# A hybrid decoder layer in fp32 high/low halves: from 512 moving weight columns to 128x128 stationary weight blocks

## The chip, the cores and the metric

The kernel runs on the 8 cores of one Trainium2 chip. Every core runs the same program on its own tokens and reads all weights itself. The time of a run is the device time of the slowest core, in microseconds (us); lower is better. Three runs of the kernel before are shown, and one more execution was profiled. TensorE (PE) has a granted clock of two levels, 2.4 and 1.2 GHz; the profile gives it as a share (1.00 and 0.50).

## The reference, cut to what matters

One layer on 528 prompt tokens (16 meta and 512 prompt) and 8 x 8 new tokens. Everything is fp32.

```python
u = rmsnorm(h, norm_mix_g[l])
z = u @ w_in[l]                       # 2048 -> q 1024 | k 256 | v 256 | xr 1024 | gr 1024
attn, k_buf, v_buf = attend(q, k, v, l)            # window of 128, sinks, relative bias
xc, conv_new = causal_conv(xr, conv_prev, conv_w[l], conv_b[l])
hr, lru_new = rg_lru(xc, pos, lru_prev, ...)       # a recurrence over all tokens
rec = (hr * jax.nn.gelu(gr.astype(jnp.float32))).astype(h.dtype)
mixed = jnp.concatenate([rmsnorm(attn.reshape(B, T, ATTN_W), attn_out_g[l]),
                         rmsnorm(rec, rec_out_g[l])], axis=-1)
h = h + mixed @ w_out[l]                           # 2048 x 2048
hid = jnp.square(jax.nn.relu(rmsnorm(h, norm_mlp_g[l]) @ w_up[l]))   # 2048 -> 8192
h = h + hid @ w_down[l]                            # 8192 -> 2048
y = rmsnorm(h, final_norm_g)
```

## The kernel before, in words

Each core owns 64 prompt tokens and the 8 new tokens of one sequence, OWN = 72. Only the recurrent branch needs more: its input xr is computed on each core for all tokens up to its own (T = 536 columns).

**Slabs.** All weights are cut into 172 slabs of 128 x 2048 fp32 (1 MB), read in the order in which they are used: 8 of xr, one for each recurrent block of 128 channels, with 4 of kv, 8 of q and 8 of gr between them (`ORDER`); then 8 of att and 8 of rec (the two halves of w_out), 64 of up, 64 of down. SP issues the loads into a ring of places (9, later 12, 16 and 18, taken over from memory that comes free); `slab_load` waits until the slab that had the place is used.

**High and low halves.** PE multiplies in fp32r, so each operand is split: ACT writes w_hi = round(w) (`high`, L746, three buffers), DVE writes w_lo = w - w_hi over the raw slab (`low`, L976). The activations are split too, and three products are summed: w_hi x_hi, w_hi x_lo, w_lo x_hi.

**PE.** In `rows` (L507) the tokens are stationary and the weights move:

```python
for j in range(KS):                   # 4 slices of 512 columns
    for x in (hi, lo) if w is wh else (hi,):
        ins = nc.tensor.matmul(ps[0:t1 - t0, bank, :], x[:, k0 + j, t0:t1], w[:, j * CB:(j + 1) * CB], ...)
```

That is 12 matmuls a slab, each with a load of 128x72 (the tokens) ahead and 512 weight columns moving; the result is token-major (72 rows x 512 channels). kv has two token groups, of 128 and 72, so 24 matmuls. In `xr` (L490) the weight block of 128x128 is stationary and the tokens move in two halves of 268 columns: 96 matmuls a slab, result channel-major. An fp32r or f32 matmul always brings its own load.

**Between the stages.** Token-major results have to be turned before they can be stationary again: `turn_rows` (L600), four transposes for 512 channels, for q, the gelu branch, h and each of the 16 groups of hid. Since the result has one row per token, the factor of an rmsnorm is a per-row scalar and is applied when the matmul's result is taken out of PSUM (L1230 for att and rec, L1258 for up). `spread_gain` (L695) spreads the final gain over the rows by eight matmul instructions with a single row. The recurrence of block n (ACT: tanh, exp, sqrt; DVE: taps, decay, scan; `gates`, L568, on PE) is spread between the slabs of block n + 1; the last one lies in the att slabs, its squares are summed on POOL (L958 to L961), and `mixed_sums` (L660) gives the norm. ACT and DVE have the work of each stage written out in order, `high(s + 3)` and `low(s + 3)` once a slab.

Of the kernel before, what the change touches and what calls it, by code (L numbers as in the profile page):

```python
# [13 lines left out]
CORES = 8  # L24
P = 128
# [31 lines left out]


# [4 lines left out]
S_OUT = TP + HIST  # L63

# [10 lines left out]
KS = SLAB // CB  # L75
BETWEEN = [["kv"] * 4, ["q"] * 4, ["q"] * 4, ["gr"] * 2, ["gr"] * 2, ["gr"] * 2, ["gr"] * 2, []]
# [7 lines left out]
N_UP = D_FF // CB  # L84
N_OUT = D_MODEL // CB
S_ATT = len(ORDER)
S_REC = S_ATT + N_OUT * HEADS // KS
S_UP = S_REC + N_OUT * NB // KS
S_DOWN = S_UP + N_UP * KT // KS
SLABS = S_DOWN + N_OUT * HT // KS  # L90

RING, FROM_ATT, ONCE, FROM_REC = 9, 3, 4, 2
PLACES = RING + FROM_ATT + ONCE + FROM_REC

S_FROM_ATT = X_SLAB[5] + 2 + RING
S_ONCE = S_ATT - 1 + RING + FROM_ATT
S_FROM_REC = S_ONCE + ONCE + 5
JOINS = {S_FROM_ATT + i: RING + i for i in range(FROM_ATT)}  # L100
JOINS.update({S_ONCE + i: RING + FROM_ATT + i for i in range(ONCE)})
JOINS.update({S_FROM_REC + i: RING + FROM_ATT + ONCE + i for i in range(FROM_REC)})

ONCE_AFTER = {S_ONCE + i: a for i, a in enumerate((1, 2, 2, 3))}
IS_ONCE = range(RING + FROM_ATT, RING + FROM_ATT + ONCE)

HI_RING = 3

GAIN_BANKS = [0, 1, 4, 5]
Y_ACT = 896  # L110

XG = 2

X_DVE = [1, 3, 5, 7, 9, 11, 13]

S_START = 4

SQ_POOL = 12


def x_by_act(k):

    return k + 1 - sum(i <= k for i in X_DVE)


def slabs_ahead(n):

    return list(range(X_SLAB[n] + (2 if n else S_START), X_SLAB[n + 1] + 2))


def _places():

    place, before = [], []
    nxt = 0
    for s in range(SLABS):
        if s < RING or s in JOINS:
            place.append(JOINS.get(s, s))
            before.append(None)
        else:
            while place[nxt] in IS_ONCE:  # L140
                nxt += 1
            place.append(place[nxt])
            before.append(nxt)
            nxt += 1
    return place, before
# [6 lines left out]
         ("g_att", HEADS), ("g_rec", NB), ("g_mlp", KT), ("sink_p", PAIRS), ("sink_s", 1), ("h0", NB * HIST),  # L152
         ("hist", NB * HIST)]
# [8 lines left out]
def _groups():  # L162

    out = []
    for name in ("kv", "q", "gr"):
        slabs = [i for i, k in enumerate(ORDER) if k == name]
        per = KT // KS
        out += [(name, slabs[i:i + per]) for i in range(0, len(slabs), per)]
    for name, first, count, per in (("att", S_ATT, N_OUT, 2), ("rec", S_REC, N_OUT, 2), ("up", S_UP, N_UP, KT // KS),
                                    ("down", S_DOWN, N_OUT, HT // KS)):  # L170
        out += [(name, list(range(first + i * per, first + (i + 1) * per))) for i in range(count)]
    return out

# [3 lines left out]
G_KV, G_Q, G_GR, G_ATT, G_REC, G_UP, G_DOWN = (next(i for i, g in enumerate(GROUPS) if g[0] == n)  # L177
                                               for n in ("kv", "q", "gr", "att", "rec", "up", "down"))
# [14 lines left out]
def hymba_core(nc, weights, x_t, x_own, params, consts, rel_bias, onehot, gy_mask, key_mask, force, w_gates, cache_kt,  # L193
               cache_v, cache_k_rows, cache_v_rows, g_fin, y, kv_prev_o, kv_own_o, conv_o, lru_o, keep_k, keep_v):
# [16 lines left out]


    X_BYTES = KT * T * 4
    reg_x = region(2 * X_BYTES)
    x_hi = sb("x_hi", [KT, T], F32R, reg_x)
    x_lo = sb("x_lo", [KT, T], F32R, reg_x + X_BYTES)
    x_raw = sb("x_raw", [KT, T], F32, reg_x + X_BYTES)

    def part(at, limit):
        at = [at]  # L220

        def take(name, shape, dt=F32):
# [7 lines left out]
    GROUP = KS * T * 4  # L230
    once_at = [reg_x, reg_x + GROUP, reg_x + X_BYTES + GROUP, reg_x + X_BYTES + 2 * GROUP]
    h = sb("h", [D_MODEL], F32, reg_x + X_BYTES)
    assert SLAB * 4 <= GROUP and D_MODEL * 4 <= GROUP
    HID_BYTES = HT * OWN * 4
    hid_hi = sb("hid_hi", [HT, OWN], F32R, reg_x)
    hid_lo = sb("hid_lo", [HT, OWN], F32R, reg_x + X_BYTES + GROUP)
    others = part(reg_x + HID_BYTES, reg_x + X_BYTES)
    u_hi = others("u_hi", [KT, OWN], F32R)
    u_lo = others("u_lo", [KT, OWN], F32R)
    hid_tm = others("hid_tm", [2, CB])  # L240
    u_f = others("u_f", [2, KS, OWN])
    reg_rec = reg_x + X_BYTES + GROUP + HID_BYTES
    others = part(reg_rec, reg_x + 2 * X_BYTES)
    rec = others("rec", [NB, OWN])
    rec_hi = others("rec_hi", [NB, OWN], F32R)
    rec_f = others("rec_f", [NB, OWN])
    rec_lo = sb("rec_lo", [NB, OWN], F32R, reg_rec + 2 * NB * OWN * 4)

    w_hi = [small(f"w_hi{i}", [SLAB], F32R) for i in range(HI_RING)]
    place_at = [region(SLAB * 4) for _ in range(RING)]  # L250
# [3 lines left out]
    REC_BYTES = 7 * LB + 2 * 2 * P * 4  # L254
    reg_l = region(REC_BYTES)
    assert REC_BYTES >= FROM_REC * SLAB * 4
# [4 lines left out]
    t_e = sb("t_e", [LT], F32, reg_l + 4 * LB)  # L261

    hs = xp[:, HIST:CONV_IN]
    forced = sb("forced", [LT], F32, reg_l + 5 * LB)
    rb = sb("rb", [T], F32, reg_l + 6 * LB)
    gate_w = sb("gate_w", [2, 2, P], F32, reg_l + 7 * LB)
    nx_var = sb("nx_var", [T], F32, reg_l + 4 * LB)
    nx_root = sb("nx_root", [T], F32, reg_l + 3 * LB)
    nx_a = sb("nx_a", [T], F32, reg_l + 2 * LB)


    ATT_BYTES = 4 * (NKEY * (2 * PAIRS + 1) + 2 * NKEY_S + 2 * KV * P * 3 + KV * (WINDOW + OWN) + HEADS * OWN
                     + KV * 4 * P + 2 * ROWS_S)
# [106 lines left out]
    def turn_bank(i):  # L380
        return 2 + i % 2
# [6 lines left out]
    def r_of(name, rows=OWN):  # L388
        return nrm[0:rows, NRM[name], 2:3]
# [1017 lines left out]
```

## Time and profile before

| | before |
|---|---|
| median of 3 runs (lowest to highest) | 651.39 us (649.47 to 651.54) |
| the profiled execution: time, span of its slowest core | 650.16 us, 648.4 us |
| granted clock, mean of that core | 0.976 |
| PE matmuls, busy | 3013, 611.9 us (94%) |
| PE loads (PEld), busy | 3013, 415.4 us (64%) |
| DVE, ACT, POOL busy | 543.6, 436.9, 35.3 us |
| of it L976 (low), L746 (high), x172 each | 391.7 us, 327.7 us |
| moved by DMA, mean rate | 190.01 MB, 293 GB/s |

Matmuls are pipelined, and their ends in the record are modelled: the distance between two starts says what one costs, its own duration does not. PEld is the load of the stationary operand, which runs beside a matmul. The granted clock is given as a mean of a stretch.

### The profile page before, as it was taken

The numbers are of one execution on the slowest core, as the hardware profiler recorded it, in microseconds if no ns is written. First come the engines' busy times: TensorE is split into PE (matmuls) and PEld (weight loads), VectorE is DVE, ScalarE is ACT, GpSimd is POOL, SyncE is SP. The second block draws the span as 40 slices with busy tenths as digits, with TensorE's granted clock in tenths as the row PEclk, the third lists the DMA queues.
The fourth block names the chain that finished last, engine by engine and source line by source line (L and its number), as shares of the span: only waits on it lengthen the run. The fifth ranks groups of instructions, "written<-read, shape, count | busy, mean of one in ns | idle before, by whom it ended". The sixth has DMA issues, their size and how long they took to land.

```text
span 648.4 us, 7661 instructions; the slowest of 8 cores (645.4 to 648.4 us)
## 1 busy us (share of the span) xinstructions
PE 611.9 (94%) x3013; PEld 415.4 (64%) x3013; DVE 543.6 (84%) x496; ACT 436.9 (67%) x373; POOL 35.3 (5%) x23
## 2 busy tenths in 40 slices
PE   0699999999999978999999999999999999999994
PEld 0686977988798744666666666666656666666652
DVE  6999679797769899989889898898876888888774
ACT  5824686595658664877777777777756767766663
POOL 3800000000010016000000000000000000000000
PEclk9799999999999997999999999999999999999998
DMA  8959859855377979699999999999999999999991
GB/s 230 333 137 320 270 160 275 301 201 203 130 268 255 350 263 331 208 327 347 329 345 347 336 335 330 336 352 343 336 338 334 340 348 342 335 338 337 338 336 40
DMA packets 31173, 190.01 MB, mean 293 GB/s; under 512 B 3705, under 2 KB 6497, under 8 KB 9049
## 3 DMA queue, kind: packets, MB, share of 16 engines
q1 hardware_dynamic: 30190, 188.49, 86.7%
q10 hardware_dynamic: 948, 1.04, 0.6%
q8 instruction: 24, 0.39, 0.2%
q14 instruction: 11, 0.09, 0.1%
HBM read 187.96 MB, written 1.80 MB: 293 GB/s over the span
## 4 chain that ended last, share of the span: by engine, by line
PE 73%; DVE 11%; DMA 7%; ACT 4%; issue 2%; POOL 1%; POOLq 1%; SPq 0%; DVEq 0%; ACTq 0%
PE ps L507 60%; PE ps L490 8%; DMA w_raw<-weights 7%; DVE w_lo L976 4%; PE ps L568 2%; ACT w_hi L746 1%; DVE x_lo L1020 1%; POOL rec L960 1%; PE ps L600 1%; DVE xp L1086 1%; POOLq L1393 1%; DVE x_hi L1015 1%; DVE xc L1062 1%; ACT L787 1%; PE ps L695 1%
## 5 line engine op out<-in xcount | busy, mean ns | idle before, releaser
L976 DVE TENSOR_TENSOR w_lo<-w_raw,w_hi 128x2048 fp32r<-128x2048 f32 x172 | 391.7, 2288 | 55.3 <-ACT w_hi L746 54.7
L746 ACT ACTIVATE w_hi<-w_raw 128x2048 fp32r<-128x2048 f32 x172 | 327.7, 1915 | 112.0 <-PE ps L507 83.1
L507 PE MATMUL ps<-w_hi,hid_lo 128*72 128x512 f32 x256 | 101.5, 397 | 0.0
L507 PE MATMUL ps<-w_hi,hid_hi 128*72 128x512 f32 x256 | 101.2, 395 | 0.1
L507 PE MATMUL ps<-w_hi,u_hi 128*72 128x512 f32 x256 | 101.3, 396 | 0.0
L507 PE MATMUL ps<-w_hi,u_lo 128*72 128x512 f32 x256 | 100.3, 392 | 0.0
L490 PE MATMUL ps<-x_hi,w_hi 128*128 128x268 f32 x256 | 56.6, 304 | 19.7 <-ACT w_hi L746 14.6
L507 PE MATMUL ps<-w_lo,hid_hi 128*72 128x512 f32 x256 | 69.9, 395 | 0.7 <-DVE w_lo L976 0.6
L507 PE MATMUL ps<-w_lo,u_hi 128*72 128x512 f32 x256 | 69.6, 393 | 0.0
L490 PEld LDWEIGHTS ps<-x_hi,w_hi 128*128 128x128 f32 x256 | 42.3, 198 | 21.7 <-ACT w_hi L746 14.6
L490 PE MATMUL ps<-x_lo,w_hi 128*128 128x268 f32 x256 | 54.5, 296 | 0.0
L507 PEld LDWEIGHTS ps<-w_lo,hid_hi 128*72 128x72 f32 x256 | 35.8, 142 | 25.7 <-DVE w_lo L976 3.8
L507 PEld LDWEIGHTS ps<-w_hi,hid_hi 128*72 128x72 f32 x256 | 36.2, 142 | 24.6 <-issue 2.5
L507 PEld LDWEIGHTS ps<-w_hi,hid_lo 128*72 128x72 f32 x256 | 36.4, 142 | 23.0 <-issue 0.6
L507 PEld LDWEIGHTS ps<-w_lo,u_hi 128*72 128x72 f32 x256 | 36.2, 141 | 22.9
L507 PEld LDWEIGHTS ps<-w_hi,u_hi 128*72 128x72 f32 x256 | 36.2, 141 | 21.5
L507 PEld LDWEIGHTS ps<-w_hi,u_lo 128*72 128x72 f32 x256 | 36.2, 141 | 21.4
L490 PEld LDWEIGHTS ps<-x_lo,w_hi 128*128 128x128 f32 x256 | 42.2, 199 | 0.0
L507 PE MATMUL ps<-w_hi,x_hi 128*72 128x512 f32 (+1 forms) x96 | 39.4, 411 | 0.0
L507 PE MATMUL ps<-w_hi,x_lo 128*72 128x512 f32 (+1 forms) x96 | 38.5, 401 | 0.0
L490 PE MATMUL ps<-x_hi,w_lo 128*128 128x268 f32 x256 | 38.2, 293 | 0.0
L490 PEld LDWEIGHTS ps<-x_hi,w_lo 128*128 128x128 f32 x256 | 35.1, 196 | 0.0
(203 smaller groups left out, 569.1 us busy)
## 6 DMA issues: line engine op xcount, KB each, us to landing
w_raw<-weights SPq DMA_DIRECT2D x172, 1024.0 KB, 16.5
x_raw<-x_t SPq DMA_DIRECT2D x8, 536.0 KB, 12.7
gate_w<-w_gates ACTq DMA_DIRECT2D x6, 128.0 KB, 6.7
h<-x_own SPq DMA_DIRECT2D x1, 576.0 KB
gy_dram<-gy SPq DMA_DIRECT2D x1, 512.0 KB
bias_p<-gy_dram SPq DMA_DIRECT2D x8, 48.0 KB
y<-h SPq DMA_DIRECT2D x1, 324.0 KB
forced<-force SPq DMA_DIRECT2D x1, 269.5 KB, 20.1
```

Of the source, the lines that this page charges most:

```text
L490: ins = nc.tensor.matmul(ps[:, half, 0:HALF], w[:, k * P:(k + 1) * P], x[:, k, half * HALF:(half + 1) * HALF], start=k == 0 and x is x_hi ...
L507: ins = nc.tensor.matmul(ps[0:t1 - t0, bank, :], x[:, k0 + j, t0:t1], w[:, j * CB:(j + 1) * CB], start=first and j == 0 and w is wh and x ...
L568: ins = nc.tensor.matmul(ps[:, 2 + 2 * gi + c, 0:w], gate_w[:, n % 2, gi, :], xc[:, c * LH:c * LH + w], start=True, stop=True)
L600: ins = nc.tensor.transpose(ps[:, bank, j * OWN:(j + 1) * OWN], src[0:OWN, j * P:(j + 1) * P], ident[0:OWN, 0:OWN])
L695: ins = nc.tensor.matmul(ps[0:OWN, GAIN_BANKS[j], :], ones[0:1, 0:OWN], gain[0:1, j * CB:(j + 1) * CB], start=True, stop=True)
L746: A(w_hi[s % HI_RING][:, :], w_raw[PLACE[s]][:, :], ACT.Copy).then_inc(hi_ready, 1)
L787: ins = A(dst[:, c * LH:c * LH + w], ps[:, b + c, 0:w], ACT.Tanh, bias=half_b[:, gi, n:n + 1], scale=0.5)
L960: step(nc.gpsimd.tensor_tensor(t[:, 0:w, :], t[:, 0:w, :], t[:, w:2 * w, :], ALU.add))
L976: v.tensor_tensor(w_lo[p][:, :], w_raw[p][:, :], w_hi[s % HI_RING][:, :].bitcast(F32), ALU.subtract).then_inc(lo_ready, 1)
L1015: v.tensor_scalar(x_hi[:, k, :], x_raw[:, k, :], col("g_mix", k), None, ALU.mult).then_inc(xhi_dve, 1)
L1020: v.scalar_tensor_tensor(x_lo[:, k, :], x_raw[:, k, :], col("g_mix", k), x_hi[:, k, :].bitcast(F32), ALU.mult, ALU.subtract).then_inc(xlo_ ...
L1062: ins = v.scalar_tensor_tensor(xc[:, :], xp[:, j:j + LT], col("conv_w", n + j * NB), xc[:, :], ALU.mult, ALU.add)
```

## The change

All stages but kv, attention and gates now have weight blocks of 128x128 stationary. The tokens' high and low halves lie side by side and move together: 2 x 72 columns over a w_hi block, 72 over a w_lo block. A slab is 16 blocks, so it takes 16 + 16 matmuls. `tile_slabs` and `pair_slabs` cut the weights so that a slab of q, gr or up holds the 16 input blocks of one output tile of 128 channels, one of att or rec 8 input blocks of two output tiles, one of down the 16 output tiles of one hid tile. Results are channel-major, so `turn_rows` and `spread_gain` go. The sum over w_hi x_lo lands beside the rest and is added when it is taken out.

In that layout the factor of a norm differs from column to column. att and rec are scaled ahead of their matmuls (`mix_scale`), q and gr on POOL, hid on DVE; sums of squares are spread over all partitions by f32 matmuls with a stationary block of ones (h_sums, mixed_sums, y_sums). Up and down slabs alternate, down two behind, with hid in a ring of four tiles and the 16 output tiles in six PSUM banks from down's first slab to its last. The ring has 10 places and 8 more from x. In front, x is split by ACT and DVE first and squared afterwards, with two reductions on DVE in place of POOL's adds. The mask `forced` shrinks to 11 columns of the parameters.

```diff
-RING, FROM_ATT, ONCE, FROM_REC = 9, 3, 4, 2
-PLACES = RING + FROM_ATT + ONCE + FROM_REC
+LAG = 2
+LATE = []
+for _j in range(HT + LAG):
+    LATE += [("up", _j)] * (_j < HT) + [("down", _j - LAG)] * (_j >= LAG)
+HID_RING = LAG + 2
+RING, FROM_X = 10, 8
+PLACES = RING + FROM_X
...
-        def rows(s, k0, outs, first, last):
-            wh, wl = w_hi[s % HI_RING], w_lo[PLACE[s]]
-            pe.wait_ge(hi_ready, s + 1)
-            for w in (wh, wl):
-                if w is wl:
-                    low_ready(s)
-                for bank, hi, lo, t0, t1 in outs:
-                    for j in range(KS):
-                        for x in (hi, lo) if w is wh else (hi,):
-                            ins = nc.tensor.matmul(ps[0:t1 - t0, bank, :], x[:, k0 + j, t0:t1], w[:, j * CB:(j + 1) * CB],
...
+        def tiles(s, outs, both, first, last):
+            pe.wait_ge(hi_ready, s + 1)
+            for place, pairs in outs:
+                for b, k in pairs:
+                    ins = mm(place, w_hi[s % HI_RING][:, b * P:(b + 1) * P], both(k), start=first, stop=False,
+                             skip_group_check=True)
+                    first = False
+            ins.then_inc(hi_used, 1)
+            pe.wait_ge(lo_ready, s + 1)
+            for place, pairs in outs:
+                for b, k in pairs:
+                    ins = mm(place[:, 0, :], w_lo[PLACE[s]][:, b * P:(b + 1) * P], both(k)[:, 0, :], start=False,
+                             stop=last and (b, k) == pairs[-1], skip_group_check=True)
+            ins.then_inc(slab_used, 1)
...
+            elif name in ("att", "rec"):
+                pe.wait_ge(mix_lo_ready, which + 1)
...
+                if j == 0:
+                    pe.wait_ge(u_lo_ready, N_MIX)
+                tiles(s, [(halves(bank, 0)[:, 0, :, :], every)], lambda k: u_s[:, :, k, :], True, True)
+
+        def down(s, j):
+            pe.wait_ge(hi_ready, s + 1)
+            pe.wait_ge(hid_lo_ready, j + 1)
...
             if s >= HI_RING:
-                act.wait_ge(slab_used, s - HI_RING + 1)
+                act.wait_ge(hi_used, s - HI_RING + 1)
+                act.wait_ge(lo_ready, s - HI_RING + 1)
             A(w_hi[s % HI_RING][:, :], w_raw[PLACE[s]][:, :], ACT.Copy).then_inc(hi_ready, 1)
...
+        def mix_scale(i):
+            step(bc_rsqrt(i + 1, r_mix[:, i, :]))
+            f = mix[i][1][:, :, :]
+            v.tensor_tensor(f, f, over_tiles(r_mix[:, i, :], NB), ALU.mult).then_inc(mix_scaled, 1)
...
+            if kind == "up":
+                dve.wait_ge(slab_used, s + 1)
...
+                step(v.tensor_copy(z, sums[:, 0, 1, :]))
+                v.tensor_tensor(z, sums[:, 0, 0, :], z, ALU.add).then_inc(taken, 1)
+                v.scalar_tensor_tensor(a, z, 0.0, r_mlp[:, :], ALU.max, ALU.mult).then_inc(hid_ready, 1)
+                step(v.tensor_tensor(f, a, a, ALU.mult))
+            low(s + HI_RING)
+            if kind == "up":
+                dve.wait_ge(hid_hi_ready, j + 1)
+                v.tensor_tensor(hid_s[:, j % HID_RING, 1, :], f, hid_s[:, j % HID_RING, 0, :].bitcast(F32), ALU.subtract)\
+                    .then_inc(hid_lo_ready, 1)
...
+    def tile_slabs(w):
+        return w.reshape(KT, P, -1, P).transpose(2, 1, 0, 3).reshape(-1, P, SLAB)
```

## Rows read from the trace of the kernel before

**Rows 1.** The page, the span in 40 slices of 16.2 us: granted clock and transfer rate.
```profile
PEclk9799999999999997999999999999999999999998
GB/s 230 333 137 320 270 160 275 301 201 203 130 268 255 350 263 331 208 327 347 329 345 347 336 335 330 336 352 343 336 338 334 340 348 342 335 338 337 338 336 40
```

**Rows 2.** The chain of waits: start us, us, what; whole span, some of its pieces.
```profile
27.38 1.84 DVE x_lo L1020
...
30.74 0.79 DVE x_lo L1020
...
64.79 11.87 PE ps L490 x96
...
239.87 3.14 POOL rec L958
...
253.99 0.29 PE ps L660 x2
...
392.21 0.26 PE ps L600 x4
392.47 11.09 PE ps L507 x48
...
598.49 32.90 DMA w_raw<-weights
...
639.68 0.69 DVE h L1269
...
643.34 0.46 DVEq L1393
```

**Rows 3.** Groups of instructions: operation, shapes, count, busy us, mean ns.
```profile
L976 DVE TENSOR_TENSOR w_lo<-w_raw,w_hi 128x2048 fp32r<-128x2048 f32 x172 | 391.7, 2288 | 55.3 <-ACT w_hi L746 54.7
L746 ACT ACTIVATE w_hi<-w_raw 128x2048 fp32r<-128x2048 f32 x172 | 327.7, 1915 | 112.0 <-PE ps L507 83.1
...
L1108 DVE TENSOR_REDUCE stat<-probs 128x4 f32<-128x768 f32 x1 | 1.0, 953 | 0.0
```

**Rows 4.** Timeline: start us, us; end of the last xr, and an up slab.
```profile
213.32 0.40 PE L507 MATMUL ps<-w_hi,o_hi 128*72 128x512 f32 x1
...
403.88 0.39 PE L507 MATMUL ps<-w_hi,u_lo 128*72 128x512 f32 x1
403.89 0.14 PEld L507 LDWEIGHTS ps<-w_hi,u_hi 128*72 128x72 f32 x1
404.11 0.40 PE L507 MATMUL ps<-w_hi,u_hi 128*72 128x512 f32 x1
```

**Rows 5.** Timeline: loads of 128 columns, one alone and two in a row.
```profile
38.43 0.19 PEld L507 LDWEIGHTS ps<-w_hi,x_lo 128*128 128x128 f32 x1
...
174.65 0.30 PEld L649 LDWEIGHTS ps<-pt_s,cv 128*128 128x128 f32 x2 [0.33 <-issue]
```

**Rows 6.** Stretches: from:to, length, busy us of PE, PEld, DVE, ACT, POOL, granted clock, DMA.
```profile
172.20:176.00 3.80, 3.80 (x18) 2.27 (x17) 2.74 (x7) 3.20 (x3) 0.00 (x0) 1.00 0.87 343
176.40:179.80 3.40, 3.40 (x10) 1.95 (x9) 3.40 (x2) 1.43 (x3) 0.00 (x0) 0.51 0.39 152
...
238.60:241.20 2.60, 0.50 (x3) 0.02 (x1) 2.57 (x4) 1.37 (x2) 1.33 (x1) 1.00 0.18 50
241.30:248.00 6.70, 5.65 (x13) 2.94 (x14) 6.70 (x5) 4.72 (x3) 6.54 (x3) 0.50 1.00 334
...
479.80:483.40 3.60, 3.60 (x10) 1.05 (x9) 2.84 (x2) 1.91 (x1) 0.00 (x0) 1.00 1.01 339
483.70:487.10 3.40, 3.40 (x10) 1.89 (x9) 0.75 (x1) 0.00 (x0) 0.00 (x0) 0.50 1.00 328
```

**Rows 7.** Timeline at the lower clock: loads of the first xr, matmuls of 512 columns.
```profile
24.34 0.50 PEld L490 LDWEIGHTS ps<-x_hi,w_hi 128*128 128x128 f32 x2 [1.04 <-issue]
24.73 0.56 PEld L490 LDWEIGHTS ps<-x_lo,w_hi 128*128 128x128 f32 x2
...
484.43 0.63 PE L507 MATMUL ps<-w_hi,hid_lo 128*72 128x512 f32 x1
484.86 0.63 PE L507 MATMUL ps<-w_hi,hid_hi 128*72 128x512 f32 x1
```

More of the change, by code:

```diff
@@ L162, in _groups @@
 def _groups():
-    out = []
-    for name in ("kv", "q", "gr"):
+    out = [("kv", [i for i, k in enumerate(ORDER) if k == "kv"])]
+    for name in ("q", "gr"):
         slabs = [i for i, k in enumerate(ORDER) if k == name]
[L167 to L171, printed above, removed]
+        out += [(name, slabs[i:i + KT2]) for i in range(0, len(slabs), KT2)]
+    out += [("att", [S_ATT + i]) for i in range(N_MIX)]
+    out += [("rec", [S_REC + i]) for i in range(N_MIX)]
+    out += [("up", [S_UP + i]) for i, (kind, _) in enumerate(LATE) if kind == "up"]
     return out
@@ L468, in _, with xr_block @@
     def _(pe):
-        def low_ready(s):
-            pe.wait_ge(lo_ready, s + 1)
+        mm = nc.tensor.matmul
+        def xr_block(s, k, part_hi, first, last):
+            lhs = (w_hi[s % HI_RING] if part_hi else w_lo[PLACE[s]])[:, k * P:(k + 1) * P]
+            for a in (0, 1) if part_hi else (0,):
+                for half in range(2):
+                    ins = mm(ps[:, half, 0:HALF], lhs, x_s[:, a, k, half * HALF:(half + 1) * HALF],
+                             start=first and a == 0, stop=last)
+            return ins
         def xr(n):
@@ L689, in _ @@
                     gates(n)
-        def spread_gain():
-            pe.wait_ge(gain_landed, 16)
-            for j in range(N_OUT):
-                ins = nc.tensor.matmul(ps[0:OWN, GAIN_BANKS[j], :], ones[0:1, 0:OWN], gain[0:1, j * CB:(j + 1) * CB],
-                                       start=True, stop=True)
-            ins.then_inc(gain_ready, 1)
-        for s in range(S_ATT, SLABS):
+        for s in range(S_ATT, S_UP):
             slab(s)
-            if s == S_DOWN + HT // KS // 2:
-                spread_gain()
@@ L726, in _ @@
[L726 to L734 removed]
+                mixed_sums(1)
@@ new lines, in _ @@
+            if s > S_REC:
+                h_sums_of(s - S_REC - 1)
+        for i, (kind, j) in enumerate(LATE):
+            s = S_UP + i
+            if kind == "up":
+                slab(s)
+            else:
+                down(s, j)
+            if i == 0:
+                h_sums_of(N_MIX - 1)
+        for b, (_, m0, n) in enumerate(Y_BANKS):
+            pe.wait_ge(y_squared, b + 1)
+            for m in range(m0, m0 + n):
+                ins = mm(ps[:, 6, 0:OWN], ones, y_sq[:, m, :], start=m == 0, stop=m == KT - 1)
@@ L944, in _ @@
+        root(4, r_bc[:, 0, :], r_bc[:, 1, :])
     @block.gpsimd
@@ L1182, in _ @@
                 mask_bias()
+            for g in range(G_Q, G_ATT):
+                if X_SLAB[n] < last_slab(g) < X_SLAB[n + 1]:
+                    add_low(g)
             if n == 5:
@@ L1187, in _ @@
         low(S_ATT + 2)
-        for s in range(S_ATT, SLABS):
+        for s in range(S_ATT, S_UP):
+            g = GROUP_OF[s][0]
+            if s > S_REC:
+                u_low(s - 1 - S_REC)
+            low(s + HI_RING)
+            if s == S_ATT + 1:
+                decay(NB - 1)
+            if s == S_ATT + 3:
+                states(NB - 1)
+                dve.wait_ge(gel_ready, 2)
+                step(v.scalar_tensor_tensor(rec[:, :, :], gel[:, :, :], 0.5, hs_own[:, :, :], ALU.mult, ALU.mult))
+                with_gain(1, "g_rec")
+            if s == S_REC - 1:
+                mix_var(1)
+                mix_scale(1)
+                mix_low(1)
+            residual(g)
```

979 lines of the change are left out of this document (463 added, 516 removed).

## The prediction

> **What bounds the kernel now.** I read the page's slices first [rows 1]: from about slice 19 (300 us) on, the DMA engines are full and move 330 to 350 GB/s, where the first half had many slices below 300. Then the chain of waits [rows 2]: up to 598 us it is PE alone, four up slabs (48 matmuls) and their transposes taking 11.09 + 0.26 us, 2.84 us a slab. A slab is 1.05 MB, which at 340 GB/s takes 3.08 us, so PE outruns the transfers, eats up the ring, and at 598 us the chain passes to the weight DMA. The late half thus has two limits near each other, PE at 2.84 and DMA at 3.08 us a slab; DVE's low part (2.29 us) and ACT's high part (1.9 us) [rows 3] are below both.
>
> Within a slab, the timeline [rows 4] shows matmuls of 512 columns starting every 0.23 us (403.88, 404.11). That is the moving side: the 72-column load beside it starts with the matmul before and is gone in 0.14 us. In the xr slabs, where the load has 128 columns and 268 columns move, 96 matmuls take 11.87 us [rows 2], 0.124 us each; load and matmul overlap there too.
>
> **The main price: 32 loads of 128 columns a slab.** The change turns 12 matmuls of 512 columns into 16 of 144 and 16 of 72, each behind a 128x128 load of its own. How long may such a load hold the array? One with 72 columns shows 0.14 us and one with 128 shows 0.19 [rows 4, 5], about 0.9 ns for each column more. Two loads with nothing between them are the better row [rows 5]: the pair at 174.65 us is done in 0.30 us where one takes 0.19, so the second began 0.11 us behind the first. So a slab takes at least 32 x 0.109 = 3.49 us at full clock, and the moving columns, at the 0.42 to 0.45 ns each that 0.23 us for 512 leave, stay below it (144 columns at that rate and 0.02 are 0.08). Ends: 0.107 (handing over hidden) and 0.124 (the xr pace): 3.42 and 3.97 us. I take 3.49. This alone puts PE above the DMA's 3.08.
> The Trainium skill ("TensorE: Matmul & The Clock Gate", LDWEIGHTS) gives a load as its columns divided by 1.2 in ns, 107 for 128: the trace agrees. The same page (Part 3, what overlaps) says that a load overlaps running matmuls only when the row group differs; [rows 4] speak against it, as every load there has the same 128 rows and 0.23 us would be about 0.29.
>
> **The second price: the clock.** In [rows 6] the granted clock is at its lower level (1.2 GHz) after three kinds of stretches. After 238.6:241.2 PE had waited. But from 479.80 to 483.40 it was busy in all of 3.60 us, with eight one-row matmuls, and the clock stood at 0.50 right behind; from 172.2 to 176.0 it was busy throughout too, with short matmuls behind 128-column loads, and 0.51 followed. After dense stretches of 512 or 268 columns it never fell. So not idleness alone but what streams decides. Ahead of each rise PE ran long matmuls without a gap, 512 columns every 0.43 us at 1.2 GHz [rows 7], the array streaming all the time. The new kernel's late half has no such stream to offer: its array waits for loads between short matmuls, as in the stretch at 172.2, at either level. So I expect: the first wait of PE after the last xr slab drops the clock, and it stays down to the end. Such waits are certain: rec's norm now has to be finished before its first matmul, and u must be whole before the first up slab.
> A load at half clock: 512 columns took 0.43 us there, twice their 0.213 at 2.4 GHz. Doubled, 0.107 gives 0.214. The pair at 24.34 us [rows 7] is done in 0.50 us and the next one, spaced by a 268-column matmul (0.22 us at 1.2 GHz), in 0.56; so one load shows about 0.33 there, and the second of the first pair began 0.17 behind the first: a lower end, 5.4 us a slab. I take 0.214, because the array's columns doubled exactly: 6.85 us a slab. Upper end 0.222 (7.1 us).
>
> **The sum**, against the profiled execution (span 648.4, time 650.16; the median of the runs is 651.39, 0.2% above).
> - Start. Before, xr(7) ended at 213.3 [rows 4]. Front: x's high and low parts go first, without POOL's adds beside them, under which DVE's x_lo took 1.84 us where the last one took 0.79 [rows 2]; xr(0) ends some 10 us earlier. It is paid back: squares come after, and two reductions over 8 tiles, 4288 elements each, cost about 5 us each by 0.95 us for 768 [rows 3], and kv's second slab waits for their sum. Net -4 us.
> - q and gr: 16 slabs. Full clock +0.72 each; where it falls within a block, +4.1, until the next xr raises it. I take a third of them low: 11 x 0.72 + 5 x 4.1 + 3 for xr's slow beginnings = +31. Bounds: +11.5 (all full) and +45. q and gel transposes go (-1). att starts at 240.
> - att: one slab full, seven low, and gates(7), 3.7 at half clock by its eight instructions of 270 columns: 55, to 295. The last recurrence and POOL's squares and sums of rec (239.87 to 253.99, 14 us [rows 2]) hide in these 55 us.
> - rec's norm: the final norm of before, with its residual, square, root and scale, takes from 639.68 to 643.34 [rows 2], 3.7 us; the new one has no square there but scale, high and low of 576 columns: PE waits 5, to 300. No cover: before, the scale was made on the way out, behind the matmuls.
> - rec: 8 x 6.85 = 55, plus 16 f32 sums of h with two loads of ones each (an f32 matmul is two instructions, as the x2 for one sum at 253.99 [rows 2] shows), 32 x 0.214 = 7: to 362. Last u tiles: 3, to 365.
> - 128 up and down slabs x 6.85 = 877: to 1242. The transposes (16 x 0.26) and spread_gain (3.6 [rows 6]) that go are already out of this count; DVE's five small steps of an up slab (72 columns each; 512 take 0.69 [rows 2], so 0.2 each at most) lie under it. So does the order: down(j) needs hid(j) two slabs back, 6.85 us each against 2.29 + 1.
> - Tail: 16 f32 sums of y with 32 loads of ones, 7, variance, root and scale 4, store 3: 14. Before 9.
> - SP: h moves ahead of slab 10 (576 KB, 1.7 us), force (269.5 KB) and gain go; PLACES stay 18. ACT's high also waits for lo_ready three slabs back, and releases w_hi earlier. All zero beside a PE of 6.85; cover gone (full clock), DVE at 2.29 + about 1 in an up slab is still under 3.49.
> Sum 1256, plus 2 around the span: **1258 us**.
>
> **Rivals.**
> *Clock stays up (0.19).* The dense loads may count as work. For: no stretch of the trace has this very stream. Against: [rows 6], busy and yet low. att at 221, att done 251, rec's chain (POOL at 239.9 before [rows 2], here some 8 later, 14 on POOL, 5) to 267, 31 to 298, 3, then 128 x 3.49 = 447 to 748, tail 10: **760**; with 0.124 us a load 830. The Trainium skill ("TensorE: Matmul & The Clock Gate", "What's actually happening") has only idleness bring the lower level back; by that rule this is the forecast, 760 us. The stretch at 479.80 is against it.
> *Mixed (0.05)*: it falls and rises in turns, 830 to 1180.
> *Loads don't overlap (0.02)*: 16 x (0.107 + 0.060 + 0.107 + 0.030) = 4.86 us a slab, 144 x 1.37 = 197 more than 760: about 960.
> *Faster (0.10 with "same").* The load is dearer in the record than in the array, and pace follows the moving columns: 16 x (0.077 + 0.047) = 2.0 us a slab. It decides as soon as a load costs under 3.08 / 32 = 0.096 us. Then DMA binds the late half as now; the front gains 4 and the 16 early slabs 12 us, so loads run earlier by that; tail +1: **636**. Against: no two 128-column loads stand nearer than 0.11 us [rows 5].
>
> **Numbers.** Low clock 0.64, own range 1195 (att at full clock, early start) to 1310 (0.222 us and a late start). For 8 in 10 the range must take in the full-clock case: 745 to 1310. A measurement tells 0.3% from no change: faster 0.08, same 0.02, slower 0.90.
>
> **What would show it.** PEclk at 5 in the slices from some 240 us on; matmuls starting every 0.21 us in up and down; PEld busy near all of the span and ahead of PE's columns; DMA share falling to half; ACT and DVE waiting for PE. PEclk at 9 with starts every 0.11 us means the first rival; a slab near 2 us and DMA share 9 the last. If at half clock the loads follow each other by 0.17 us, the mechanism stands and the time is near 1050.

## The result and the profile after

The changed kernel takes 1305.31 us (median of 4 runs, 1267.31 to 1310.51), the kernel before beside it 650.43 us (649.04 to 651.54). In some executions part of the cores ran about 38 us longer at a lower mean clock (0.56 against 0.59), so every comparison from here on is between executions without that: 1267.3 to 1267.9 us for the changed kernel, 1.9489 times the kernel before (95% interval 1.943 to 1.9548). The changed kernel is thus slower by 617 us. The profiled execution took 1267.31 us, with a span of 1265.5.

The page of the changed kernel: busy time of each engine, and the span in 40 slices (31.6 us each here), the rows that answer to [rows 1].

```profile
PE 1210.1 (96%) x6185; PEld 1193.4 (94%) x6185; DVE 602.4 (48%) x842; ACT 443.5 (35%) x423; POOL 12.4 (1%) x24
...
PEclk9699998865555555555555555555555555555555
...
GB/s 269 233 233 223 226 107 121 289 207 153 133 134 134 153 148 166 142 158 166 139 162 158 143 165 150 150 166 141 159 165 138 163 156 143 167 134 1 1 1 19
```

Counted from 0, PEclk stands at 5 from slice 9 (285 us) to the end. The DMA engines, full in the late half before, now move some 150 GB/s, while PE and its loads are busy in nearly all of that time. The last GB/s are low because the ring runs 18 slabs ahead, and 18 slabs of 6.83 us are 123 us, four slices.

The groups (busy us, mean ns, idle before and for whom) show who waits for whom; w_hi and w_lo answer to [rows 3].

```profile
L751 ACT ACTIVATE w_hi<-w_raw 128x2048 fp32r<-128x2048 f32 x172 | 328.2, 1911 | 508.8 <-PE ps L518 328.6
L970 DVE TENSOR_TENSOR w_lo<-w_raw,w_hi 128x2048 fp32r<-128x2048 f32 x172 | 394.5, 2295 | 189.2 <-ACT w_hi L751 186.4
...
L518 PEld LDWEIGHTS ps<-u_s,w_hi 128*128 128x128 f32 x1024 | 226.1, 333 | 2.1 <-issue 2.1
...
L1240 DVE COPY hid_z<-ps 128x72 f32<-128x72 f32 x64 | 14.9, 233 | 364.2 <-PE ps L525 364.2
```

ACT and DVE need for a slab what they needed before (1911 and 2295 ns) and sit idle for PE; it is not they that are slow. An up slab in the timeline (start, duration), against 0.23 us from matmul to matmul in [rows 4]:

```profile
501.11 3.53 PEld L518 LDWEIGHTS ps<-u_s,w_hi 128*128 128x128 f32 x16
501.18 3.67 PE L518 MATMUL ps<-u_s,w_hi 128*128 128x144 f32 x16
...
504.53 2.68 PEld L525 LDWEIGHTS ps<-u_s,w_lo 128*128 128x128 f32 x12
```

The sixteen loads of w_hi start 3.42 us before the first of w_lo: 0.214 us a load. The twelve loads of w_lo take 2.68 us in all, eleven steps and one load of 0.33 us: 0.214 again. With 144 columns behind a load and with 72 the step is the same, so these rows already say that the columns don't set it.

The stretches, in the columns of [rows 6]: PE's long wait in the kv slabs, a block of q and gr around attention's small matmuls, gr slabs and gates(6) at full clock, the wait behind the last xr, att, rec, and the late half.

```profile
43.70:64.20 20.50, 11.43 (x32) 7.97 (x33) 18.97 (x17) 1.46 (x2) 0.00 (x0) 0.50 0.53 170
...
191.40:197.20 5.80, 5.80 (x35) 4.31 (x35) 4.71 (x10) 3.44 (x5) 0.00 (x0) 1.00 0.83 308
197.30:207.40 10.10, 10.10 (x40) 9.20 (x40) 2.24 (x4) 1.23 (x3) 3.27 (x5) 0.50 0.38 126
215.00:227.00 12.00, 12.00 (x100) 11.81 (x100) 10.77 (x20) 4.81 (x5) 0.00 (x0) 1.00 0.50 176
...
241.20:247.60 6.40, 0.00 (x0) 0.00 (x0) 5.24 (x16) 2.64 (x2) 0.00 (x0) 0.80 0.98 315
247.70:261.40 13.70, 13.68 (x65) 13.70 (x65) 5.30 (x5) 3.19 (x2) 0.00 (x0) 0.50 1.01 367
275.20:309.00 33.80, 33.80 (x159) 33.80 (x160) 19.23 (x25) 9.56 (x5) 4.71 (x4) 0.50 0.35 125
314.70:374.30 59.60, 59.56 (x280) 59.59 (x280) 24.63 (x38) 21.00 (x29) 0.00 (x0) 0.50 0.37 124
...
400.00:1250.00 850.00, 850.00 (x3987) 850.00 (x3986) 348.08 (x432) 249.36 (x184) 0.00 (x0) 0.50 0.40 134
```

In the last row 3987 matmuls lie in 850 us, 0.213 us each, at 0.50 of the clock. Where it was 1.00 (215 to 227 us) about 100 lie in 12 us. The clock is down in kv's wait and in the one at 241.2, and once behind a stretch in which PE was busy throughout (191.4 to 197.2: 5.80 of 5.80). It came back at 207.5, when eight matmuls of gates (270 columns) and the first of xr (268) had run at the lower clock. Behind the last xr only gates(7) has such matmuls, and there the same happened once more (core 0):

```profile
261.56 3.75 PE ps L600 x8
...
267.25 1.73 PE L525 MATMUL ps<-o_s,w_lo 128*128 128x72 f32 x14
...
275.08 1.13 PE L518 MATMUL ps<-o_s,w_hi 128*128 128x144 f32 x4 [6.10 <-DVE h L1159]
```

The fourteen matmuls at 267.25 stand about 0.11 us apart, the pace of full clock (0.93 is the mean from 265 to 269 us). Then PE waited for 6.1 us, the clock fell in the wait, and from there to the end it stays at 0.50, on all eight cores from 320 us on.

The chain of waits, and three of PE's long waits in the first 400 us (us in total, times, longest):

```profile
32.34 10.57 DVE rb L1016
45.22 10.44 DVE sq_b L1016
...
241.10 6.62 issue
...
309.92 4.83 issue
```

```profile
PE ps L609 <- DVE sq_b L1021: 7.5, 1, 7.5
PE ps L518 <- DVE h L1159: 6.1, 1, 6.1
PE ps L508 <- DVE w_lo L970: 5.5, 1, 5.5
```

Three things were not in the forecast. First, the two reductions of the squares take 10.5 us each, and w_lo of the next kv slab stands behind one of them (5.5 us) and the input sums behind the other (7.5). Second, att can't begin when xr(7) is done: on DVE the low part of att's input (L1149) stands behind a whole scan, the three taps and the copies of two blocks, and PE goes on as it ends.

```profile
240.62 1.28 DVE L1077 TENSOR_TENSOR_SCAN xp<-t_e,t_x 128x539 f32<-128x539 f32 x1
...
244.27 2.41 DVE L1052 SCALAR_TENSOR_TENSOR xc<-xp,par,xc 128x539 f32<-128x539 f32 x3 [0.98 <-ACT xc L774]
...
246.86 0.76 DVE L1149 TENSOR_TENSOR o_s<-o_f,o_s 128x576 fp32r<-128x576 f32 x1
...
247.69 0.71 PEld L518 LDWEIGHTS ps<-o_s,w_hi 128*128 128x128 f32 x3 [6.81 <-issue]
```

The chain calls this wait "issue", that is, it names no releaser; that it is L1149 is read from the order on DVE and the times (246.86 + 0.76 = 247.62, PE starts at 247.72). Third, the 6.1 us in att are a wait for DVE's residual (L1159), which stands behind the last recurrence.

### The profile page after: what moved, and what is told of

The parts are those of the page before. It is cut to its first block, busy times and chain, and to the rows that moved or that the text cites. A ratio compares the mean times of both kernels' runs of the same rounds, so it can differ in the third digit from the quotient of the medians.

```text
span 1265.5 us, 14517 instructions; the slowest of 8 cores (1258.9 to 1265.5 us)
## 1 busy us (share of the span) xinstructions
PE 1210.1 (96%) x6185; PEld 1193.4 (94%) x6185; DVE 602.4 (48%) x842; ACT 443.5 (35%) x423; POOL 12.4 (1%) x24
## 4 chain that ended last, share of the span: by engine, by line
PE 91%; DVE 4%; ACT 2%; issue 2%; DMA 1%; SPq 1%; DVEq 0%; POOL 0%; ACTq 0%
PE ps L518 24%; PE ps L525 23%; PE ps L569 18%; PE ps L575 17%; PE ps L449 5%; PE ps L600 1%; DMA w_raw<-weights 1%; PE ps L508 1%; DVE w_lo L970 1%; DVE rb L1016 1%; DVE sq_b L1016 1%; SPq L390 1%; ACT w_hi L751 1%; PE ps L737 1%; PE ps L684 1%
## 5 line engine op out<-in xcount | busy, mean ns | idle before, releaser
L751 ACT ACTIVATE w_hi<-w_raw 128x2048 fp32r<-128x2048 f32 x172 | 328.2, 1911 | 508.8 <-PE ps L518 328.6
L970 DVE TENSOR_TENSOR w_lo<-w_raw,w_hi 128x2048 fp32r<-128x2048 f32 x172 | 394.5, 2295 | 189.2 <-ACT w_hi L751 186.4
L518 PE MATMUL ps<-u_s,w_hi 128*128 128x144 f32 x1024 | 234.7, 418 | 1.9 <-issue 1.9
L569 PE MATMUL ps<-hid_s,w_hi 128*128 128x144 f32 x1024 | 234.7, 418 | 0.0
L518 PEld LDWEIGHTS ps<-u_s,w_hi 128*128 128x128 f32 x1024 | 226.1, 333 | 2.1 <-issue 2.1
L525 PE MATMUL ps<-u_s,w_lo 128*128 128x72 f32 x1024 | 227.6, 405 | 0.0
L575 PE MATMUL ps<-hid_s,w_lo 128*128 128x72 f32 x1024 | 227.6, 405 | 0.0
L569 PEld LDWEIGHTS ps<-hid_s,w_hi 128*128 128x128 f32 x1024 | 226.1, 333 | 0.0
L575 PEld LDWEIGHTS ps<-hid_s,w_lo 128*128 128x128 f32 x1024 | 226.1, 333 | 0.0
L525 PEld LDWEIGHTS ps<-u_s,w_lo 128*128 128x128 f32 x1024 | 226.1, 333 | 0.0
L449 PE MATMUL ps<-x_s,w_hi 128*128 128x268 f32 x512 | 70.9, 297 | 14.5 <-ACT w_hi L751 14.5
L449 PEld LDWEIGHTS ps<-x_s,w_hi 128*128 128x128 f32 x512 | 67.8, 197 | 15.2 <-ACT w_hi L751 14.5
```

The source lines that it names most:

```text
L449: ins = mm(ps[:, half, 0:HALF], lhs, x_s[:, a, k, half * HALF:(half + 1) * HALF], start=first and a == 0, stop=last)
L518: ins = mm(place, w_hi[s % HI_RING][:, b * P:(b + 1) * P], both(k), start=first, stop=False, skip_group_check=True)
L525: ins = mm(place[:, 0, :], w_lo[PLACE[s]][:, b * P:(b + 1) * P], both(k)[:, 0, :], start=False, stop=last and (b, k) == pairs[-1], skip_gr ...
L569: ins = mm(halves(bank, m - m0)[:, 0, :, :], w_hi[s % HI_RING][:, m * P:(m + 1) * P], both, start=j == 0 and m == m0, stop=False, skip_gro ...
L575: ins = mm(halves(bank, m - m0)[:, 0, 0, :], w_lo[PLACE[s]][:, m * P:(m + 1) * P], both[:, 0, :], start=False, stop=j == HT - 1, skip_grou ...
L751: A(w_hi[s % HI_RING][:, :], w_raw[PLACE[s]][:, :], ACT.Copy).then_inc(hi_ready, 1)
```

## The experiments

Theory: in the late half PE is bound by its 32 loads a slab, whatever moves behind them; and they take twice as long as they must, because the clock fell at a wait and this stream doesn't raise it. Rivals: the moving columns set the pace; only idleness brings the clock down; the lower clock has another source (the transfers, or power), which no stream of matmuls changes.

### One dense burst ahead of the up slabs

```diff
+                pe.wait_ge(hi_ready, s + 1)
+                if j == 0:
+                    for _ in range(24):
+                        mm(ps[:, bank, 2 * OWN:7 * OWN], w_hi[s % HI_RING][:, 0:P], u_s[:, 0, 0:5, :].rearrange("p k t -> p (k t)"),
+                           start=True, stop=True)
```

> The changed kernel with 24 extra matmuls ahead of the first up slab, each with 360 moving columns and the same stationary block, written to columns of the bank that nothing reads; nothing is left out. Theory: the clock is low in the late half because it once fell, and the short stream behind the loads doesn't bring it back; at full clock the same stream holds it for a while (the q and gr slabs at 3.6 us did). So the burst (7 us) raises it, and slabs take 3.6 us instead of 6.8 until PE next waits. If it holds to the end: 1265 + 7 - 128 x 3.2 = about 862 us. If it falls again within a few slabs: 1265 to 1312 us, between the changed kernel and that plus 7. Rival (the low level comes from elsewhere, such as power or the transfers, and no stream raises it): 1272 to 1312 us with PEclk 5 during and behind the burst.

Measured: 854.3 us, 413 us less than the changed kernel, by 24 extra matmuls whose result nobody reads. The timeline has the burst, the windows what follows it, on core 0:

```profile
376.55 5.74 PE L560 MATMUL ps<-u_s,w_hi 128*128 128x360 f32 x24 [1.88 <-issue]
```

```profile
378.00:384.00 6.00, 6.00 (x39) 6.00 (x37) 0.00 (x0) 0.00 (x0) 0.00 (x0) 0.83 0.01 3
...
390.00:400.00 10.00, 10.00 (x92) 10.00 (x92) 9.72 (x15) 6.51 (x6) 0.00 (x0) 1.00 0.82 252
400.00:500.00 100.00, 100.00 (x898) 100.00 (x897) 80.05 (x99) 57.17 (x43) 0.00 (x0) 1.00 0.90 295
700.00:800.00 100.00, 100.00 (x898) 100.00 (x898) 79.24 (x98) 57.17 (x43) 0.00 (x0) 1.00 0.71 239
```

The clock rises in the burst and stays at 1.00 to the end, behind the very stream that stood at 0.50. 898 matmuls in 100 us are 0.1114 us each, 3.56 us a slab. The mean clock from 400 to 740 us is 1.00 on all eight cores. So neither the transfers nor anything else that grows with the work done can have held the clock down: at 1.00 this run does about twice the matmuls and moves twice the bytes in the same time (295 GB/s against 134). With 32 such loads the late half lies at 3.56 a slab, above the 3.08 of the transfers [rows 1], and the kernel stays slower than before even so.

### How much of a burst: 8 matmuls instead of 24

```diff
-                    for _ in range(24):
+                    for _ in range(8):
```

> e1_burst with 8 matmuls of 360 columns ahead of the first up slab instead of 24, 2.4 us instead of 7.2 at the lower clock. Nothing else differs. If so short a dense stretch raises the clock too, the late half is that of e1_burst: 854 - 5 = 849 us. If it doesn't: 1267 us as in the changed kernel. On some cores the one and on some the other is possible too; then the slowest core gives 1267 and the spans of the cores fall into two groups, about 850 and 1265. I hold the second or third for more likely (0.6).

Measured: 1270.3 and 1278.5 us, and the cores fall into two groups, the third of the expected cases. Span and mean clock of some cores of the profiled run:

```profile
core 2: 849.1 us, clock 0.902
core 3: 1268.2 us, clock 0.586
...
core 6: 1276.7 us, clock 0.579
```

Six cores came up and two didn't, in one execution of one program; on core 3 the clock reads 0.50 in every stretch of 2 us from 376 to 390 us, so it never rose there. In the other three executions one, two and three cores stayed low, and not always the same ones. With 24 matmuls and the same stream behind them, all eight cores came up in each of the five executions. The slowest core counts, so a burst that is just short gives nothing.

### 144 moving columns for both halves of the weights

```diff
-                    ins = mm(place[:, 0, :], w_lo[PLACE[s]][:, b * P:(b + 1) * P], both(k)[:, 0, :], start=False,
+                    wide = s >= S_UP
+                    ins = mm(place if wide else place[:, 0, :], w_lo[PLACE[s]][:, b * P:(b + 1) * P],
+                             both(k) if wide else both(k)[:, 0, :], start=False,
```

(and the same in `down`).

> In the up and down slabs the low weight blocks multiply both halves of the tokens, 144 moving columns instead of 72 in 16 of the 32 matmuls (it adds the product of both low parts, nothing is left out). Theory, a slab is bound by its 32 loads: at the lower clock no change, 1300 us within 1%, matmuls still every 0.213 us. If the longer stream is enough to raise the clock, 3.6 us a slab, 860 us. Rival, the moving columns set the pace: 16 x 72 more columns a slab at 1.2 GHz is 0.96 us, x 128 = 123 us slower, about 1425 us.

Measured: 1267.4 us, the changed kernel's time to 0.1 us, with a third more columns in the late half. These columns are free, and the fuller stream doesn't raise the clock either.

### 72 moving columns everywhere

```diff
-                    ins = mm(place, w_hi[s % HI_RING][:, b * P:(b + 1) * P], both(k), start=first, stop=False,
+                    thin = s >= S_UP and k > 0
+                    ins = mm(place[:, 0, :] if thin else place, w_hi[s % HI_RING][:, b * P:(b + 1) * P],
+                             both(k)[:, 0, :] if thin else both(k), start=first, stop=False,
```

> In the up and down slabs all matmuls have 72 moving columns but the first of each up slab and those of the first down slab: the product of w_hi with the tokens' low half is left out there. The number of loads stays 32. Theory, bound by loads: no change, 1300 us within 1%. Rival, the moving columns set the pace: 15 to 16 x 72 columns less a slab at 1.2 GHz, 0.9 us x 128 = 115 to 123 us faster, about 1185 us.

Measured: 1267.4 us once more. From 72 to 144 columns in every matmul the time at the lower clock is the same; the columns' rival would have had at least 115 us less here and 123 us more above.

### The fuller stream with the burst

Both edits together, the burst of 24 and 144 columns throughout.

> Both edits together: the burst of 24 matmuls of 360 columns ahead of the first up slab, and 144 moving columns in all 32 matmuls of the up and down slabs. Theory: the burst raises the clock and the fuller stream holds it better than the one of 108 columns on average, so the late half takes 3.6 us a slab to the end: 1265 + 7 - 128 x 3.2 = about 862 us, PEclk 9 behind the burst. If the clock falls again all the same: 1270 to 1315 us. Rival of the loads (columns set the pace at full clock too): 16 x 0.030 us more a slab, 925 us.

Measured: 854.1 us, against 854.3 with the burst alone, where the columns' rival gave 925. So the loads set the pace at full clock too.

### The thin stream with the burst

The burst of 24 and the 72 columns.

> The burst ahead of the first up slab, and in the up and down slabs 72 moving columns in all matmuls (w_hi with the tokens' low half left out, but for the first of each up slab and the first down slab). Loads and their number are as in e1_burst, and PE has just as little to wait for. Theory, what streams decides over the clock, not whether PE is idle: this thinner stream doesn't hold it, the clock falls right behind the burst with PE busy throughout, and the time is that of the changed kernel, 1265 + 7 = 1272 us (up to 1312). Rival, only waits bring the clock down: it stays up as in e1_burst, 854 us.

Measured: 1268.6 us. On core 0, the windows behind the burst:

```profile
384.00:390.00 6.00, 6.00 (x47) 6.00 (x46) 2.17 (x8) 2.06 (x2) 0.00 (x0) 0.81 0.23 72
390.00:400.00 10.00, 10.00 (x48) 10.00 (x49) 6.10 (x10) 4.24 (x4) 0.00 (x0) 0.50 0.48 172
...
700.00:800.00 100.00, 100.00 (x470) 100.00 (x471) 42.98 (x55) 29.20 (x23) 0.00 (x0) 0.50 0.42 152
```

The burst ran from 377.5 to 383.2 us, the clock came up in it and was down again by 388 us, with PE and PEld busy in 6.00 of 6.00 and 10.00 of 10.00 us. All eight cores came up and were back at 0.50 by 392 us, and in the other executions every core took 1262 us or more. The edit changes nothing but how many columns stream behind the same loads. So this tests by itself a step of the prediction that rested on two short stretches of [rows 6]: the clock can fall without a wait. The Trainium skill ("TensorE: Matmul & The Clock Gate", "What's actually happening") has only idleness bring the lower level back; this run is against it, and the measurement decides.

### 24 loads a slab

```diff
-                for b, k in pairs:
+                for b, k in pairs[1::2] if s >= S_UP else pairs:
                     ins = mm(place[:, 0, :], w_lo[PLACE[s]][:, b * P:(b + 1) * P], both(k)[:, 0, :], start=False,
...
-                for m in range(m0, m0 + n):
+                for m in [m for m in range(m0, m0 + n) if m % 2 or j == HT - 1]:
                     ins = mm(halves(bank, m - m0)[:, 0, 0, :], w_lo[PLACE[s]][:, m * P:(m + 1) * P], both[:, 0, :],
```

(with the burst of 24).

> The kernel with one burst ahead of the up slabs, and in the up and down slabs (but the last) only 8 of the 16 matmuls with low weight blocks: half of the product w_lo x_hi is left out, 24 loads a slab instead of 32. Theory, a slab is bound by its loads at full clock too: 24 x 0.1115 = 2.68 us, and with the transfers at 3.08 us a slab behind a full ring of 18 the end lies between 128 x 0.89 = 114 us less (740 us, never short of data) and 128 x 0.5 = 63 us less (791 us). Rival, the moving columns set the pace (2880 of 3456): 3.57 x 0.83 = 2.97 us a slab, 777 us, which the transfers' limit would cover. A slab time of 2.68 us while the ring lasts decides.

Measured: 764.7 us in one execution, between the two ends. An up slab and the down slab behind it in the timeline:

```profile
550.67 1.87 PEld L518 LDWEIGHTS ps<-u_s,w_hi 128*128 128x128 f32 x16
...
552.46 0.97 PEld L525 LDWEIGHTS ps<-u_s,w_lo 128*128 128x128 f32 x8
...
553.36 1.87 PEld L574 LDWEIGHTS ps<-hid_s,w_hi 128*128 128x128 f32 x16
...
555.40 0.97 PEld L580 LDWEIGHTS ps<-hid_s,w_lo 128*128 128x128 f32 x8 [0.18 <-DVE w_lo L975]
```

```profile
500.00:600.00 100.00, 99.44 (x858) 96.90 (x858) 97.51 (x125) 68.51 (x55) 0.00 (x0) 1.00 1.00 340
```

The up slab's 24 loads take 2.69 us (550.67 to 553.36), 0.112 each: the time goes with the number of loads, by 8 x 0.112 a slab. But in the down slab behind it the loads wait 0.18 us for DVE's w_lo. DVE is busy 97.5% and takes 5.6 us for two slabs, 2.8 a slab, and the DMA engines are full at 340 GB/s. So DVE's limit comes right behind that of the loads, ahead of the one I had named (2.68 by the loads, 3.08 by the transfers behind a full ring).

In two other executions of this run a single core lagged far behind: 1084.8 us at a mean clock of 0.58 and 1047.1 at 0.61, with most others near 760. With 24 loads at 0.213 us, 5.1 us a slab instead of 2.8 would add some 300 us, so by this estimate these cores spent nearly the whole late half at the lower clock. The burst is that of the runs above; whether it failed to raise them or the clock fell right behind it, no trace shows.

### The front: adds instead of reductions

```diff
-            step(v.tensor_reduce(dst[:, :], sq[:, k0:k0 + X_HALF, :].rearrange("p k t -> p t k"), AX.X, ALU.add))
+            for w in (4, 2):
+                step(v.tensor_tensor(sq[:, k0:k0 + w, :], sq[:, k0:k0 + w, :], sq[:, k0 + w:k0 + 2 * w, :], ALU.add))
+            step(v.tensor_tensor(dst[:, :], sq[:, k0, :], sq[:, k0 + 1, :], ALU.add))
```

(with the burst of 24).

> The kernel with one burst ahead of the up slabs (e1_burst, 854 us where undisturbed), and in its front the two reductions over 8 tiles of squares (10.56 and 10.51 us each in the trace of the changed kernel) become adds of halves, 4, 2 and 1 tiles, 3752 contiguous elements, about 4.3 us each by 0.79 us for 536 elements. Theory, the reductions on DVE cost the front its gain: PE's wait for the input sums (48 to 56.5 us) and the clock that fell in it go, xr(1) starts 10 to 12 us earlier: 842 us. Rival (PE there waits for the slabs' transfers or for ACT's squares, and DVE was only the last named): no change, 851 to 855 us.

Measured: 843.2 us, 11.1 less than with the burst alone. The timeline:

```profile
40.70 3.70 DVE L1022 TENSOR_TENSOR sq<-sq 128x2144 f32<-128x2144 f32 x2 [1.73 <-ACT sq L775]
...
44.44 0.72 DVE L1023 TENSOR_TENSOR sq_b<-sq 128x536 f32<-128x536 f32 x1
```

The adds take 4.5 us where the reduction took 10.5, over the same numbers; xr(1) starts at 64.7 us instead of 75.6. That is where it started before (the row at 64.79 in [rows 2]), so the front's early x is worth nothing even then. xr(0) ends 9.5 us earlier than before (28.9 against 38.4), and that is spent again: PE waits 1.8 us for the w_hi of a slab that comes late, and 3.8 us for the sum of ACT's squares, which are taken behind x now; the clock falls in that wait, and the next 16 kv matmuls take 6.1 us where 16 later ones take 3.8. The rest, some 2 us, I have not taken apart; the small matmuls of the sums lie there.

### More bursts, in att and rec

```diff
+                if s in (S_ATT, S_ATT + 3, S_REC):
+                    for _ in range(24):
+                        mm(ps[:, bank, 0:5 * OWN], w_hi[s % HI_RING][:, 0:P], mix[which][2][:, 0, 0:5, :].rearrange("p k t -> p (k t)"),
+                           start=True, stop=True)
```

(with the burst of 24 ahead of up and the adds in front).

> e5_adds with two to three more bursts of 24 matmuls of 360 columns: ahead of the first att slab, of the fourth (behind PE's wait for the residual) and of the first rec slab. Theory: att (61 us with its wait) and rec (60 us) run at full clock, 8 x 3.6 each, with gates(7), the sums of h, the bursts and the waits some 52 and 37 us, so 30 us less than e5_adds: about 811 us. Rival (the small matmuls of the sums of h between rec's slabs, and DVE's recurrence under att, bring the clock down again or set the end of att): between 815 and 845 us.

Measured: 844.0 us, no gain over the 843.2 of the run before; the rival's range was right. The windows of att with its end, and of rec:

```profile
248.00:315.00 67.00, 52.12 (x303) 51.41 (x302) 31.53 (x47) 20.79 (x19) 4.70 (x4) 0.67 0.38 129
315.00:370.00 55.00, 52.66 (x267) 52.38 (x267) 26.52 (x40) 20.46 (x32) 0.00 (x0) 0.56 0.44 153
```

The clock means are only 0.67 and 0.56 (0.55 and 0.50 with the single burst): it came up at each burst and fell soon after. The three bursts themselves take 7.0, 6.2 and 6.8 us, about what the stretches behind them gain. I took the stream to be too thin there.

So the last run has the same bursts with the fuller stream, `wide = True` in `tiles` for q, gr, att, rec and up, and 144 columns in `down`.

> e6_bursts (four bursts, the adds in front) with 144 moving columns also in the matmuls with low weight blocks of q, gr, att, rec, up and down; the product of both low parts is added, nothing is left out. In e6_bursts the clock rose at each burst but fell again within 7 to 14 us, while PE was busy, in att and at rec's first sum of h. Theory, the stream there was too thin to hold it: with it fuller and the loads the same, rec runs at full clock, 8 x 3.6 + 8 x 0.4 + 4 = 36 us where it took 60, and att gains 5 to 10: 842 - 30 = about 812 us. Rival (the f32 sums with their own loads of ones bring it down whatever the others do, or DVE's recurrence sets att's end): 835 to 845 us.

Measured: 841.1 us, 3 less than e6_bursts, where 30 were expected; the two runs were on different chips, so even the 3 us can't be put down to the edit. My theory fell: the fuller stream, 288 columns for two loads, didn't hold the clock in rec. The timeline of rec (core 7), from the end of its second slab on:

```profile
318.22 0.31 ACT L929 ACTIVATE h_sq<-h 128x144 f32<-128x144 f32 x1
...
318.58 0.67 PE L696 MATMUL ps<-h_sq,con 128*128 128x72 f32 x4 [0.43 <-ACT h_sq L929]
...
320.37 2.29 DVE L982 TENSOR_TENSOR w_lo<-w_raw,w_hi 128x2048 fp32r<-128x2048 f32 x1 [1.52 <-ACT w_hi L763]
...
324.11 0.67 PE L696 MATMUL ps<-h_sq,con 128*128 128x72 f32 x4 [1.29 <-ACT h_sq L929]
```

```profile
305.40:318.00 12.60, 12.58 (x88) 12.60 (x88) 3.26 (x5) 2.20 (x3) 0.00 (x0) 0.87 0.17 57
318.00:325.00 7.00, 5.28 (x46) 4.99 (x45) 3.81 (x7) 4.08 (x8) 0.00 (x0) 1.00 0.68 232
325.00:362.00 37.00, 37.00 (x179) 37.00 (x177) 18.51 (x26) 14.34 (x21) 0.00 (x0) 0.51 0.39 136
```

At full clock a rec slab is over in 3.6 us, and the chain of small steps from its last matmul to the sum of h (residual on DVE, u and square on ACT, in order behind high and low parts for later slabs) becomes PE's wait: PE is busy in only 5.28 of 7.00 us, and about 1.5 us after the second wait the clock is down; at the lower clock the wait is hidden again. In att the clock fell in the two waits for DVE's residual, 6.2 and 3.7 us in this run, behind the last recurrence. My expectation had it fall there with PE busy, which the trace doesn't bear out.

That the waits bring the clock down in rec is my reading of the order, not a test. The rival named in the expectation, the f32 sums between the slabs, stands: no run took the sums out or shortened the chain, and what the waits cost by themselves was not taken apart from what the clock adds. With 841 us this is the fastest version of the new layout that was measured with all products in it; none came near the kernel before.

## Why the prediction was right, and where its steps missed

The forecast of 1258 us, with a low clock from the last xr slab on, was the case that came: 1267.3 in the profiled execution, inside its own range. The two terms that carry it, 32 loads a slab and the clock, were right in kind and size; several small steps missed, and their misses cancelled in good part, which was luck. By its steps, on core 0:

- **32 loads a slab set the pace**: shown by 72, 108 and 144 columns at the lower clock and 108 and 144 at full clock (no change), and by 24 loads (2.69 us). Load to load it is 0.111 to 0.112 us at full clock where I took 0.109, between the row of the pair [rows 5] and the upper end; so 3.56 us a slab, not 3.49. The Trainium skill ("TensorE: Matmul & The Clock Gate", LDWEIGHTS) gives 107 ns for 128 columns; the runs have 4% more.
- **The clock falls and stays down**: right for the late half. That the stream doesn't raise the clock is shown by the changed kernel itself, that only the clock made it 6.83 us a slab by the burst. But the first wait that brought it down was neither rec's norm nor u; it was att's low part on DVE behind a recurrence (6.9 us from the end of xr(7) to att), which I had at nothing. And it did not stay down from there: gates(7) brought it back for about one slab of att, and a second wait took it away. (The sum had one slab of att at full clock too, but not for this reason.)
- **6.85 us a slab**: 128 slabs from 377.5 to 1252.1 us, with the last sum of h, are 6.83 each, 874.6 us for a forecast of 877. The reason given, that everything doubles exactly, is not quite what the runs have: a load goes from 0.111 to 0.213 us, 1.92 times, and 512 columns from the 0.23 us of [rows 4] to 0.43. The lower end, 0.17 us by the pair of [rows 7], didn't come in any run.
- **Front, -4 us**: failed. It cost +11 (xr(1) starts at 75.6 us, before at 64.79 by [rows 2]). The early x was there (xr(0) ended at 28.9 us, about as forecast), but the reductions were mis-sized: 5 us each by the contiguous 768-element row of [rows 3], 10.5 us measured for 4288 elements read with a stride. (That row makes 4 results and these make 536; whether the stride or their number doubles the price of an element, no run separates.) w_lo of a kv slab was queued behind one of them, and the clock fell in the wait (0.50 from 43.7 to 64.2).
- **q and gr, +31 us less 1**: mis-sized, about +16.5 (xr(7) ended at 240.8; 213.3 + 11 + 16.5). I took a third of the 16 slabs at the lower clock; only one of them was (6.1 us), behind attention's small matmuls. This miss (13.5 too much) hid the front's (15 too little): I had att start at 240, near the 240.8 at which xr(7) ended, by luck.
- **att**: 55 us forecast, 61.8 measured, by a second wait of 6.1 us for DVE's residual, behind the recurrence. I had written that the last recurrence hides in att; only its POOL part does.
- **rec's norm 5, rec and h sums with u 65, tail 14**: 5.3, 62.8 and 13.4.
- Sum of the misses: 15 - 13.5 + 6.9 + 6.8 + 0.3 - 2.2 - 2.4 - 0.6 = +10.3, against the 9.5 by which the span, 1265.5, lies over 1256 (the rest is rounding of the stages).

The rivals: that the clock stays up came true only with a burst, and then at 854 instead of 760 us. Of these 94 us some 50 are att and rec at the lower clock, with the waits there, and 15 the front. That loads don't overlap (4.86 us a slab) falls by the 3.56 us measured at full clock, and that a load costs under 0.096 us, so that the transfers bind, by 0.111.

## What to carry to other kernels

Count the loads before turning operands round: with 128x128 blocks stationary, a weight slab here cost its number of loads times 0.111 us (two loads a block, for the high and the low part), and few tokens behind each load save nothing: 72 to 144 columns took the same time. Then look at the clock as a state, not as a share: if a stage of short matmuls follows a wait, a few us of dense matmuls ahead of it can be worth hundreds, but make the burst long enough for all cores (8 matmuls here were not, 24 were), look at every core and more than one execution, and first take away the waits behind it, in which the clock fell again in att. When a queue is written by hand, ask for each step on DVE what long operation stands before it: the waits that the forecast lacked, of 5.5 to 7.5 us each, were for small steps behind long ones.

## What was not expected of the hardware

- 24 matmuls of 360 columns (5.7 us) changed the time by 413 us: the same stream of loads ran for 456 us (128 x 3.56) at 2.4 GHz behind them, and for 874 us at 1.2 GHz without them.
- With 72 instead of 108 columns on average behind each load, the clock fell with PE busy throughout; the time of a run can thus jump by 414 us (854.3 to 1268.6) when a third of the columns is left out.
- The same program with 8 such matmuls ended, in one execution, with six cores at 843.5 to 858.3 us and two at 1268.2 and 1276.7.
- A reduction over tiles read with a stride took 10.5 us for 4288 elements, 2.45 ns each; adds of contiguous halves did it in 4.5 us.
